# Constants loaded later, chunk projection spread over all attention beats, rotary angles computed in the down projection, final scaling on two engines

### Which function is being tuned?

```python
def first_block(x, ...):
    h = rmsnorm(x, attn_norm_w); proj = h @ w_in                  # 24 tiles of 128 columns
    (q_a, k_a, v_a, q_b, k_b, v_b, g_b, g_c, x_c) = split(proj)
    y_sb = stick_breaking_attention(q_a, k_a, v_a)                # 4 heads
    y_ch = chunked_relpos_attention(rmsnorm(q_b), rmsnorm(k_b), v_b, rel_bias)   # 8 heads
    y_cv = g_b * causal_conv3(g_c * x_c, conv_w)
    x = x + group_rmsnorm(concat([y_sb, y_ch, y_cv]), out_norm_w) @ w_out
    h = rmsnorm(x, ffn_norm_w)
    return x + (silu(h @ w_gate) * (h @ w_up)) @ w_down

def second_block(x, positions, ...):
    z = rmsnorm(x, norm1_g) @ w_in_2 + b_in_2
    glu_val, glu_gate, q, k, v, g_conv, g_attn = split(z)
    conv_out = silu(layernorm(causal_conv31(glu_val * sigmoid(glu_gate)))) @ w_conv_out
    attn_out = swa_sink_attention(rope(q, positions), rope(k, positions), v, sinks) @ w_attn_o
    x = x + (sigmoid(g_conv) * conv_out + sigmoid(g_attn) * attn_out) @ w_out_2
    x = x + peer(rmsnorm(x, norm2_g), ...)       # scores, top 16 of 128 twice, gated expert sum
    return rmsnorm(x, final_g)
```

### What was edited?

The bias table's load waits until weight slots 0 and 1 are split, and the constants are loaded after the first weight slot is converted; the first weight slot comes in parts of 512 and 1536 columns, where it came in two of 1024. The pieces of the first projection are spread over 34 beats, where they had 31. Six of the eight groups of the attention's output are split within beats 26 to 34, the order of the last two groups is swapped, and the second half of the small convolution moves to beat 34. The positions are loaded and the rotary angles computed ahead of the sums of the down projection, in the tile `tmp`, and ScalarE takes their sine ahead of the first tiles of `in2`. The low part of the first slot of `in2` moves from GpSimd to VectorE, and each tile's low part there comes one tile later. In the layer norm, the weight slots of `co` are converted earlier. The last norm's sum leaves its last addition to PE, and three of eight output tiles are scaled by ScalarE and GpSimd.

```diff
...
-CH_DENSE = 31
+CH_DENSE = 34
...
-GROUP_NORMS = {0: 4, 1: 5, 2: 8, 3: 11, 6: 12, 4: 13, 7: 14, 5: 15}
-GROUP_ORDER = [0, 1, 2, 3, 6, 4, 7, 5]
-GROUP_BEAT = {3: 0, 5: 1, 14: 2, 22: 3, 28: 6, 30: 4, 34: 7}
+GROUP_NORMS = {0: 4, 1: 5, 2: 8, 3: 11, 6: 12, 4: 13, 5: 14, 7: 15}
+GROUP_ORDER = [0, 1, 2, 3, 6, 4, 5, 7]
+GROUP_BEAT = {3: 0, 5: 1, 14: 2, 22: 3, 29: 6, 30: 4}
+SPLIT_BEAT = {26: 0, 27: 1, 28: 2, 32: 3, 33: 6, 34: 4}
...
-CONV_BEAT = {24: (0, 0, 2), 25: (0, 2, 4), 26: (0, 4, 5), 31: (1, 0, 2), 32: (1, 2, 5)}
+CONV_BEAT = {25: (0, 0, 2), 26: (0, 2, 4), 27: (0, 4, 5), 34: (1, 0, 5)}
...
@@ -245,7 +248,6 @@
...
+        angles_in = lnb[:, 0, :].bitcast(I32)
+        angles = tmp
...
             x_pair(0)
-            sp.dma_start(raw[:, 0, 0:1024], ins["w_slots"][0, :, 0:1024]).then_inc(sem("w0_raw"), 16)
+            sp.dma_start(raw[:, 0, 0:512], ins["w_slots"][0, :, 0:512]).then_inc(sem("w0_raw"), 16)
             x_pair(1)
-            sp.dma_start(raw[:, 0, 1024:2048], ins["w_slots"][0, :, 1024:2048]).then_inc(sem("w_raw0"), 16)
+            sp.dma_start(raw[:, 0, 512:2048], ins["w_slots"][0, :, 512:2048]).then_inc(sem("w_raw0"), 16)
...
-                sp.wait_ge(sem("y_t"), k + 1)
+            for k in range(POOL_TILES, KD):
+                sp.wait_ge(sem("y_t"), k - POOL_TILES + 1)
                 sp.dma_start(out[:, k, :], pf[:, k, :]).then_inc(sem("out_done"), 16)
...
+            pool.wait_ge(sem("w_lo"), 2 + 2)
             pool.dma_start(bt[:, :, :], ins["rel_tiles"].rearrange("h p m -> p h m")).then_inc(sem("bt_loaded"), 16)
...
-            lows(FIRST["down"] + 2, FIRST["in2"] + 1)
+            lows(FIRST["down"] + 2, FIRST["in2"])
...
+            pool.wait_ge(sem("y_r"), 1)
+            pool.wait_ge(sem("y_g"), POOL_TILES)
+            for k in range(POOL_TILES):
+                pool.tensor_tensor(pf[:, k, :], pf[:, k, :], fln[:, 1, :], ALU.mult).then_inc(sem("y_p"), 1)
...
-            act.dma_start(cst[:, :, :], ins["cst"]).then_inc(sem("cst_in"), 16)
...
             for k in range(KD):
                 if k % 2 == 0:
                     act.wait_ge(sem(f"x_in{k // 2}"), 16)
                 x_high(0, k)
-                if k == 1:
+                if k == 0:
                     first_high("w0_raw", 0)
-                if k == 3:
+                if k == 2:
                     first_high("w_raw0", 1)
+                    act.dma_start(cst[:, :, :], ins["cst"]).then_inc(sem("cst_in"), 16)
             high(1, 1)
...
                 if n and any(t % 2 for t in tiles_done_in(n - 1)):
                     high(g, g % 2)
                     g += 1
-                if n == CH_BEATS - 2:
-                    act.wait_ge(sem("ch_sc"), CH_STEPS)
-                    for j in GROUP_ORDER[0:2]:
-                        group_high(j)
-                if n == CH_BEATS - 1:
-                    for j in GROUP_ORDER[2:5]:
-                        group_high(j)
+                if n in SPLIT_BEAT:
+                    act.wait_ge(sem("ch_sc"), min(n, CH_STEPS - STEPS if n < CH_STEPS else CH_STEPS))
+                    group_high(SPLIT_BEAT[n])
             assert g == FIRST["out1"] + 2
             heads_out(CH_PAIRS - 1)
-            group_square(SB_PAIRS + CH_PAIRS - 1)
+            group_square(5)
             norm_read(14)
-            group_high(4)
+            group_square(7)
+            group_high(5)
             norm_read(15)
             group_high(7)
-            group_high(5)
             tiles_to_x("out1", 1)
             norm(1, 4)
...
                     act.activation(zt(hidh, i * 2 + q), hid[:, q, :], ACT.Copy).then_inc(sem("hid_h"), 1)
+            act.dma_start(angles_in, ins["positions"]).then_inc(sem("pos_loaded"), 16)
             g0 = FIRST["down"]
             rolled(act, COUNT["down"] - 1, 2, lambda s, r: high(s + (g0 + 2), (g0 + r) % 2))
 
             for k in range(KD):
                 x_high(2, k)
             high(FIRST["in2"] + 1, (FIRST["in2"] + 1) % 2)
+            act.wait_ge(sem("rp_a"), 1)
             for k in range(KD):
                 x_square(2, k)
-            act.wait_ge(sem("w_used"), FIRST["in2"] + 2)
-            act.dma_start(pos_i[:, :], ins["positions"]).then_inc(sem("pos_loaded"), 16)
...
@@ -824,14 +830,13 @@
                     beat(n)
                 if t == 3:
                     norm(2, 7)
+                    act.activation(csin[:, :, :], angles[:, :, :], ACT.Sin).then_inc(sem("rp_s"), 1)
+                    act.preload_act_table(ACT.Sigmoid)
                 if t >= 4:
                     in2_out(t - 1)
                 if t == 3:
                     for a in range(3):
                         in2_out(a)
-                    act.wait_ge(sem("rp_a"), 1)
-                    act.activation(csin[:, :, :], csin[:, :, :], ACT.Sin).then_inc(sem("rp_s"), 1)
-                    act.preload_act_table(ACT.Sigmoid)
...
             act.wait_ge(sem("ln_v"), 1)
             rstd(ps[:, 7, :], lnb[:, 0, :], lnb[:, 1, :], "ln", 1)
+            high(g0 + 4, g0 % 2)
             act.preload_act_table(ACT.Silu)
             for j in range(KD):
                 act.wait_ge(sem("ln_n"), j + 1)
@@ -879,9 +885,8 @@
                                ).then_inc(sem("sp_t"), 1)
                 act.wait_ge(sem("sp_t"), SPLIT["ln"] + j + 1)
                 act.activation(hh[:, j, :], tmp[:, j % 2, :], ACT.Copy).then_inc(sem("sp_h"), 1)
-                if j == 3:
-                    high(g0 + 4, g0 % 2)
-            high(g0 + 5, (g0 + 1) % 2)
+                if j == 5:
+                    high(g0 + 5, (g0 + 1) % 2)
...
                 x_square(4, k, xT, fsq, "y_sum", 0)
-            norm(4, 0, fln)
+            for k in range(POOL_TILES):
+                act.activation(pf[:, k, :], xT[:, k, :], ACT.Copy, scale=v("final", k)).then_inc(sem("y_g"), 1)
+            act.wait_ge(sem("nm_mm"), 5)
+            act.activation(fln[:, 0, :], ps[:, 0, :], ACT.Ln, bias=v("eps")).then_inc(sem("nm_ln"), 1)
+            act.wait_ge(sem("nm_ln"), 5)
+            act.activation(ps[:, 1, :], fln[:, 0, :], ACT.Exp, scale=-0.5).then_inc(sem("nm_rs"), 1)
+            act.activation(fln[:, 1, :], fln[:, 0, :], ACT.Exp, scale=-0.5).then_inc(sem("y_r"), 1)
+            for k in range(POOL_TILES):
+                act.wait_ge(sem("y_p"), k + 1)
+                act.dma_start(out[:, k, :], pf[:, k, :]).then_inc(sem("out_done"), 16)
...
-                if k == 4:
+                if k == 2:
                     pe.wait_ge(sem("w_lo"), 3)
...
-                if i == 3:
-                    norm_mean(15)
+                if i in (2, 4):
+                    norm_mean(14 if i == 2 else 15)
                 pe.wait_ge(sem("sp_l"), SPLIT["gr"] + i + 1)
...
             pe.wait_ge(sem("y_sum"), 1)
-            mean_square(4, 0, fln[:, 0, :])
+            pe.wait_ge(sem("nm_acc"), 7 * 4 + 6)
+            nc.tensor.matmul(ps[:, 0, :], mean, fln[:, 0, :], start=True, stop=False)
+            pe.wait_ge(sem("nm_sq"), 8 * 4 + KD)
+            nc.tensor.matmul(ps[:, 0, :], mean, fsq[:, (KD - 1) % 2, :], start=False, stop=True).then_inc(sem("nm_mm"), 1)
...
-                if k == 1:
+                if k == 0:
                     first_low(0)
-                if k == 3:
+                if k == 2:
                     first_low(1)
             weight_low(1)
...
                 if n in CONV_BEAT:
                     conv_part(*CONV_BEAT[n])
-                if n == CH_BEATS - 2:
-                    dve.wait_ge(sem("cv_y"), CV_TILES)
-                    for j in GROUP_ORDER[0:2]:
-                        group_low(j)
-                if n == CH_BEATS - 1:
-                    for j in GROUP_ORDER[2:5]:
-                        group_low(j)
-            assert g == FIRST["out1"] + 2
+                if n in SPLIT_BEAT:
+                    if n >= CH_STEPS:
+                        dve.wait_ge(sem("cv_y"), 1)
+                    group_low(SPLIT_BEAT[n])
+            assert g == FIRST["out1"] + 1
+            weight_low(g)
+            group_normed(5)
+            dve.wait_ge(sem("cv_y"), CV_TILES)
+            group_low(5)
             group_normed(7)
-            group_low(4)
-            group_normed(5)
             group_low(7)
-            group_low(5)
             add_to_x("out1", 1)
...
-            for k in range(KD):
-                if k < KD - 1:
-                    dve.wait_ge(sem("down_sum"), k + 1)
-                else:
-                    dve.wait_ge(sem("w_used"), FIRST["in2"] + 2)
-                dve.tensor_tensor(xT[:, k, :], xT[:, k, :], ps[:, k, :], ALU.add).then_inc(sem("x_tile"), 1)
-                x_low(2, k)
-            dve.wait_ge(sem("w_lo"), FIRST["in2"] + 1 + 2)
-            weight_low(FIRST["in2"] + 1)
-            for k in range(KD):
-                x_sum(2, k)
...
-            dve.wait_ge(sem("nm_acc"), 7 * 2 + 7)
-            chain(dve.tensor_copy(angle, pos_i[:, :]))
+            dve.wait_ge(sem("hid_l"), FF_TILES + 2)
```

(53 more changed lines are left out.)

### Where does the old version spend its time?

How to read it: one execution, slowest core, us unless ns; L and a number is a source line. 1 busy time by engine, 2 the same in 40 slices (tenths; PEclk the granted TensorE clock), 3 DMA queues, 4 the chain that set the end, 5 groups by cost and what they waited for, 6 DMA issues and landing times.

```text
span 2802.2 us, 34585 instructions
## 1 busy us (share of the span) xinstructions
PE 2740.6 (98%) x12649; PEld 2212.5 (79%) x12664; DVE 1559.2 (56%) x3213; ACT 1032.8 (37%) x1338; POOL 395.3 (14%) x112
## 2 busy tenths in 40 slices
PE   8999999999899999999999999999999999999998
PEld 6665888887676667888888888888888888888886
DVE  4456411102897887568999666666524434444444
ACT  4544422222335664323222444444422222222222
POOL 0000455543000001443443100000000000000000
PEclk9999999999999999999999999999999999999999
DMA  4111222222221112232434345444456555655553
GB/s 169 52 46 46 75 105 90 97 98 90 79 78 58 46 61 78 103 114 98 155 135 151 119 172 214 183 165 165 180 224 218 189 200 182 205 182 201 188 194 106
DMA packets 120591, 372.14 MB, mean 133 GB/s; under 512 B 6976, under 2 KB 72640, under 8 KB 91584
## 3 DMA queue, kind: packets, MB, share of 16 engines
q1 hardware_dynamic: 118400, 334.52, 33.9%
q10 hardware_dynamic: 1584, 34.54, 3.2%
q0 software_dynamic: 528, 2.10, 0.2%
HBM read 301.93 MB, written 69.21 MB: 132 GB/s over the span
## 4 chain that ended last, share of the span: by engine, by line
PE 79%; DVE 17%; issue 2%; ACT 2%; DMA 1%; DVEq 0%; SPq 0%; ACTq 0%
PE ps L996 23%; PE ps L997 23%; PE ps L998 23%; PE ps L1499 4%; DVE z L1843 3%; DVE wl L1583 1%; DVE cand_t L2087 1%; DVE cand_t L2083 1%; PE ps L1281 1%; PE ps L1169 1%; PE ps L1193 1%; DVE sel L2089 1%; DVE topi L2059 1%; DVE topi L2049 1%; DVE sc L2052 1%
## 5 line engine op out<-in xcount | busy, mean ns | idle before, releaser
L996 PE MATMUL ps<-hh,wh 128*128 128x512 f32 x1968 | 788.5, 401 | 27.8 <-DVE wl L1583 14.6
L997 PE MATMUL ps<-hl,wh 128*128 128x512 f32 x1968 | 769.7, 391 | 0.0
L998 PE MATMUL ps<-hh,wl 128*128 128x512 f32 x1968 | 769.7, 391 | 0.0
L510 ACT ACTIVATE wh<-raw 128x2048 fp32r<-128x2048 f32 x217 | 414.6, 1911 | 743.3 <-PE ps L998 741.7
L2116 DVE TENSOR_TENSOR wl<-raw,wh 128x2048 fp32r<-128x2048 f32 x101 | 231.3, 2290 | 435.7 <-ACT wh L510 435.7
L996 PEld LDWEIGHTS ps<-hh,wh 128*128 128x128 f32 x1968 | 371.4, 189 | 127.5 <-issue 22.3
L998 PEld LDWEIGHTS ps<-hh,wl 128*128 128x128 f32 x1968 | 371.2, 189 | 79.0
L997 PEld LDWEIGHTS ps<-hl,wh 128*128 128x128 f32 x1968 | 371.7, 189 | 75.1 <-issue 2.6
L996 PE MATMUL ps<-gah,wh 128*128 128x512 f32 x1024 | 398.3, 389 | 0.0
L997 PE MATMUL ps<-gal,wh 128*128 128x512 f32 x1024 | 398.3, 389 | 0.0
L998 PE MATMUL ps<-gah,wl 128*128 128x512 f32 x1024 | 398.3, 389 | 0.0
(11 more groups left out here) (243 smaller groups left out, 2914.2 us busy)
## 6 DMA issues: line engine op xcount, KB each, us to landing
raw<-in_w_slots SPq DMA_DIRECT2D x217, 1024.0 KB, 4.8
a_spill<-ast SPq DMA_DIRECT2D x64, 512.0 KB, 2.6
gate_table<-stage ACTq DMA_DIRECT2D x8, 4096.0 KB, 13.0
at<-a_spill SPq DMA_DIRECT2D x64, 512.0 KB, 5.7
tt<-gate_table SPq DMA_DIRECT2D x64, 512.0 KB, 6.7
xT<-in_x SPq DMA_DIRECT2D x4, 512.0 KB, 12.3
bt<-in_rel_tiles POOLq DMA_DIRECT2D x1, 2048.0 KB, 16.9
out<-pf SPq DMA_DIRECT2D x8, 256.0 KB, 2.2
```

Source lines behind the costliest of these rows:

```text
L510: act.activation(wh[:, b, :], raw[:, b, :], ACT.Copy).then_inc(sem("w_hi"), 1)
L996: nc.tensor.matmul(bank, whi, xhi, start=start, stop=False)
L997: nc.tensor.matmul(bank, whi, xlo, start=False, stop=False)
L998: return nc.tensor.matmul(bank, wlo, xhi, start=False, stop=stop)
```

### What were the times without the change?

| what | value |
|---|---|
| median of 3 runs | 2805.19 us (2804.62 to 2805.54) |
| the profiled execution | 2804.03 us, its span 2802.2 us |
| TensorE (PE) busy | 2740.6 us, 98% |
| VectorE (DVE), ScalarE (ACT), GpSimd (POOL) busy | 1559.2, 1032.8, 395.3 us |
| PE busy from 680 to 700, from 700 to 715 us | 17.01, 13.96 us |
| VectorE busy from 730 to 760 us | 30.00 us |
| PE waits for the first weight half (L1589) | 11.2 us, once |
| PE waits for VectorE's weight lows (L1583) | 14.6 us in 4 waits, the longest 9.0 us |
| GpSimd, one weight low of 128x2048 (L451) | 4612 ns |
| last seven scalings of the output on VectorE (L2172) | 0.75 us, then 3.97 us for six |
| matmuls for the last norm (L1003) | 1.53 us for two records |
| bias table `bt`, one load | 2048.0 KB |
| weight slot load | 1024.0 KB |

### Faster or slower?

The edit saved 1.4% of the run time.

The changed kernel takes 2767.02 us (median of 4 runs, 2765.82 to 2767.93) where the kernel before takes 2805.14 us (4 runs, 2804.62 to 2805.54): 38.1 us less, a ratio of 0.9864 with a 95% interval of 0.9847 to 0.9881. The forecast was 2776 us, with a range from 2767 to 2786; the sum of its terms was 29.5 us. The profiled executions took 2804.03 and 2767.93 us, 36.1 us apart as their spans, 2802.2 and 2766.1 us.

The account below looks back on a forecast made before the run. TensorE was taken to bound the kernel, busy for 2740.6 of 2802.2 us. The terms 4.5 + 6 + 14 + 3 + 2 = 29.5 us took 2805.2 to 2775.7; predicted 2776 us, 8 times in 10 between 2767 and 2786.

Parts of the forecast that it names:

- Opening: First 15 us and first weight loads: without the bias table and with a smaller first weight part, 4.5 us gained.
- End of the chunk attention: From 260 to 275 us: projection over 34 beats and six groups split inside them fill TensorE's idle time, 6 us.
- Second projection: From 680 to 730 us: TensorE idle 3.0 + 1.0 + 9.05 us; moving the angle chain off the path gains 14 us.
- Layer norm: From 1080 to 1100 us: 3.1 us of idle before the first weights of co, now converted earlier, gains 3 us.
- Ending: Last norm and output: an addition leaves the path, VectorE scales five of eight tiles, GpSimd's three end about as late; 2 us.
- The feared three ScalarE copies: At the ending: three ScalarE copies before the logarithm eat most of the gain from the addition (0.7 us) and matmuls.

### Why was the prediction right in its direction and too small in its sum?

The forecast was a gain of 29.5 us, from TensorE's idle time in five places. The gain is 38.1 us by medians (2805.14 to 2767.02 us) and 36.1 us by the spans of the two traces; the time came out at the lower edge of the range. The gain of a stage is read from the starts of the same matmuls in both traces. The main cause is the start of the second projection, where 18.9 us were gained up to the first scores of the attention: the rotary-angle chain left VectorE's path, and so did the delay of the low parts. With the chain's load put back behind the sums the kernel took 2773.52 us, with the low parts as before 2772.01 us, with both 2780.73 us, which is 14.1 of the 18.9 us by the traces.

- **Opening, forecast 4.5 us, measured 4.2.** The size was right, and the bias table is the cause: with its 2 MB load first again the kernel took 2773.08 us, and one weight load took 17.07 us. The smaller first weight part, which the forecast counted on too, isn't shown to help: with it and the late constants but the table first, the first norm started at 38.6 us, where the kernel before has 36.7.
- **End of the chunk attention, forecast 6 us, measured 9.1.** The mechanism was right, the size was not. With the projection's pieces in 31 beats again the kernel took 2775.09 us, and 7.0 of the 9.1 us were gone. The term counted 5.5 us of idle and hardly anything for the 1.2 GHz that was granted from 265 to 275 us. In the kernel before, filling those waits with matmuls that nobody reads kept 2.4 GHz and brought the next norm 2.6 us forward. The other 2.1 us are left to the splits, the convolution's place and the order of the groups, which weren't tried one by one. The Trainium skill's page "TensorE: Matmul & The Clock Gate" (sections "Terms" and "Part 1: The HAM clock gate") has the array at 1.2 GHz when idle and prices the time there at the lost fraction of the clock. By that rule an estimate from the granted shares (0.58 from 260 to 275 us, 0.96 from 275 to 290) is half of 13.8 us, 6.9 us, and the measurement is 2.6 us. At the first slot of `co` (0.91 from 1080 to 1100 us) it is half of 3.6 us, 1.8 us, and the measurement is 1.6 us. Behind the weights of slot 3 of the second projection (0.78 from 715 to 730 us, 0.94 from 730 to 760) it is half of 10.2 us, 5.1 us, and the measurement shows no gain.
- **Second projection, forecast 14 us, measured 17.5 (18.9 up to the first attention scores).** This is the step that failed. It took TensorE's idle time as the price (3.0 + 1.0 + 9.05 us, which leaves 0.9 for the clock), and put all of it down to the angle chain. Two things were wrong. First, the chain alone wasn't the path: its load at the old place cost 6.5 us by medians, and the low parts, which the term didn't name, were worth nearly as much, 5.0 us. They act ahead of the chain: 4.6 us were gained before the second block's first norm, and with the low parts as before that norm came 4.7 us later. Before, one tile's low part took 4.30 us beside GpSimd's weight subtraction of 4.61 us, where the others took 0.75. The Trainium skill's page "SBUF — State Buffer" (section "SBUF: two separate sides") calls the port pair of these two engines an exclusive lock for an operation with two SBUF inputs against one of GpSimd that reads SBUF; the trace agrees: GpSimd's subtraction ends at 676.96 us, and the low part, begun at 673.20, ends at 677.50, just over half a us behind it. Second, in the kernel before the stage behind is paced by VectorE and not by TensorE. In eight kernels the first scores come 93.9 to 94.9 us after the first product of VectorE's 31-tap convolution, while that product moves by 20.3 us. The change brought it 19.9 us forward, TensorE's start on slot 3 only about 14.7 us (from 729.58 to 701.62, less the lead of 13.3). For the same reason keeping 2.4 GHz behind slot 3 gained nothing: 493.4 us from the feed-forward norm to the scores, 493.0 without. Of the 19.9 us 18.9 arrived, because in the kernel after TensorE is full as well (35.00 of 35 us from 725 to 760, as VectorE is) and its own work became the limit. The forecast saw VectorE busy for 30.00 of 30 us there and didn't draw the conclusion that its start, and not TensorE's wait, is the number to take. Of the 18.9 us 4.8 stayed gained with the chain's load and the low parts both put back; the earlier sine on ScalarE is the likely cause of most of it, which no run shows. During the attention 1.4 us were given back, where 1.2 GHz was granted for longer.
- **Layer norm, forecast 3 us, measured 5.0.** The 3.1 us wait for the first weights of `co` is gone. The rest is what the idle-time sum left out again: with unused matmuls put into that wait of the kernel before, the stage got 1.6 us shorter and the granted clock from 1085 to 1090 us was 1.00, where it had been 0.66.
- **Ending, forecast 2 us, measured 0.3.** This step was wrong. The scalings on VectorE did shrink, from 5.39 us for eight to 3.38 us for five. But GpSimd, with three tiles, became the end, as the last rows of the profile after show:

```profile
2758.00 3.38 DVE L2198 SCALAR_TENSOR_TENSOR pf<-xT,vec,ps 128x512 f32<-128x512 f32 x5 [3.50 <-ACT ps L996]
2758.59 3.72 POOL L508 TENSOR_TENSOR pf<-pf,at 128x512 f32<-128x512 f32 x3 [1235.83 <-ACT at L997]
2758.78 3.10 SPq L443 DMA_DIRECT2D out<-pf  x5
2759.90 2.79 ACTq L1000 DMA_DIRECT2D out<-pf  x3
```

  GpSimd starts 0.59 us after VectorE, on the second exponential, takes 1.24 us a tile, and ends 0.93 us after it. Its last store is issued by 2762.68 us and the span ends 3.4 us later, where before the last of eight stores took 2.3 us (issue done at 2799.92 us, end at 2802.2). VectorE's own last store was issued by 2761.88 us; with the same 2.3 us it would have ended near 2764.2 us, an estimate, and the forecast 2 us would have come. From the first exponential to the end there are 8.7 us in both kernels. The feared three ScalarE copies cost next to nothing: they end ahead of the split sum, whose two pairs of matmuls ran up to 2756.61 us, and the logarithm waited 0.23 us more for it. This is read from the two traces; the ending wasn't tried by itself.

The terms that came out larger lack 3.1 + 3.5 + 2.0 us, and those that came out smaller give back 0.3 + 1.7: 29.5 + 8.6 - 2.0 = 36.1 us, the difference of the spans. What the medians have beyond it, 2.0 us, is the spread of single runs: the profiled run was 1.1 us under the median for the kernel before (2804.03 us) and 0.9 us over it for the kernel after (2767.93 us, its slowest).

### What carries over to other kernels?

Before a wait of the busy engine is priced, ask which engine paces the stage behind it. If another one is busy throughout there, take how far that engine's first piece of work moves forward, and not the length of the wait, up to the point where the first engine has no wait left: here VectorE moved 19.9 us and 18.9 us arrived. Where TensorE itself paces what follows, a wait costs its length and the time at half clock behind it, which here was 2.6 us behind waits of 5.5 us and 1.6 us behind one of 3.1 us. When work is given to a third engine at the end, its chain is the one that counts: its later start, its slower operation and its own store.

### What was unexpected of the hardware?

- More work made the kernel faster: 70 matmuls that nobody reads, put into TensorE's waits, took 2804.72 us down to 2801.34 us (ratio 0.9987, 0.9977 to 0.9996).
- A single-input scaling on VectorE took 4.7 us instead of 0.43 us in the angle chain, in the old place (704.87 to 709.58 us, where GpSimd's weight subtraction ran from 704.46 to 709.29) and in the new one (561.42 to 566.12 us, GpSimd's from 561.21 to 565.85). Both times it ended 0.3 us behind GpSimd's operation, so its length follows that one and not its own work.
- With the bias table first, a smaller first weight part and later constants let TensorE start 7.74 us into the kernel, where the kernel before starts at 11.17, and yet the opening got no shorter (first norm at 38.6 against 36.7 us, in the trace of the slowest run). The early start ran into two waits of 2.1 us, and 1.2 GHz was granted for a part of the stretch from 15 to 30 us (share 0.91).
